# Hybrid decoder trunk: unread products beside MLA's preparations, query rotation through memory, weights in two parts, four merges moved beside GLA's last unit, last tiles loaded into other buffers

**Profile.** How to read it: one execution, slowest core, us unless ns; L and a number is a source line. 1 busy time by engine, 2 the same in 40 slices (tenths; PEclk the granted TensorE clock), 3 DMA queues, 4 the chain that set the end, 5 groups by cost and what they waited for, 6 DMA issues and landing times.

```text
span 1618.5 us, 25503 instructions; the slowest of 8 cores (1608.0 to 1618.5 us)
## 1 busy us (share of the span) xinstructions
PE 1385.8 (86%) x7102; PEld 650.3 (40%) x7240; DVE 842.4 (52%) x1170; ACT 829.4 (51%) x1185; POOL 426.5 (26%) x569
## 2 busy tenths in 40 slices
PE   2776778889777878999999968999999999999983
PEld 1233333434333433344444423444444444444431
DVE  4766555544666543035556542455555555555553
ACT  1264767778546678964455422343434443434432
POOL 2113231312242222121111112233333333333331
PEclk9798999999999999999999968999999999999997
DMA  8441111111210106079511104123131322311211
GB/s 200 67 136 53 63 53 59 53 56 21 92 56 11 43 12 120 11 136 185 141 41 54 40 14 147 67 70 109 56 108 56 119 81 99 108 56 56 64 51 64
DMA packets 44277, 122.62 MB, mean 76 GB/s; under 512 B 7263, under 2 KB 19824, under 8 KB 41072
## 3 DMA queue, kind: packets, MB, share of 16 engines
q1 hardware_dynamic: 27360, 96.89, 18.3%
q0 software_dynamic: 16784, 24.10, 9.1%
HBM read 102.98 MB, written 33.69 MB: 84 GB/s over the span
## 4 chain that ended last, share of the span: by engine, by line
PE 68%; issue 8%; DVE 8%; ACT 7%; POOL 3%; DMA 3%; SPq 2%; DVEq 0%; ACTq 0%; POOLq 0%
PE ps L1221 14%; PE ps L1226 7%; PE ps L1272 7%; PE ps L1246 6%; PE ps L390 6%; PE ps L408 6%; PE ps L302 6%; PE ps L830 5%; SPq L457 2%; PE ps L828 2%; DMA wreg<-w_in 2%; PE ps L1263 1%; ACT pT L605 1%; PE ps L348 1%; PE ps L866 1%
## 5 line engine op out<-in xcount | busy, mean ns | idle before, releaser
L605 ACT ACTIVATE pT<-ps 128x1024 bf16<-128x1024 f32 (+1 forms) x320 | 279.4, 892 | 138.2 <-PE ps L393 57.3
L390 PE MATMUL ps<-qT,kT 96*128 96x512 bf16 (+3 forms) x640 | 187.9, 363 | 36.1 <-ACT pT L605 23.0
L408 PE MATMUL ps<-pT,V 128*128 128x512 bf16 (+3 forms) x613 | 175.5, 360 | 26.1 <-ACT dn L594 12.0
L302 PE MATMUL ps<-hT,wreg 128*128 128x512 bf16 (+1 forms) x622 | 162.3, 395 | 19.3 <-DVE hT L655 8.3
L1402 ACT ACTIVATE sa<-ps 128x512 bf16<-128x512 f32 x128 | 75.8, 593 | 120.7 <-PE ps L1221 70.6
L1272 PE MATMUL ps<-wpg,x1nT 128*128 128x512 bf16 x504 | 117.3, 384 | 9.0 <-ACT x1nT L1422 8.6
L1221 PE MATMUL ps<-hu,wP 128*128 128x512 bf16 x501 | 121.6, 383 | 2.8 <-issue 2.2
L505 POOL TENSOR_TENSOR dn<-dn,sg 128x512 f32<-128x512 f32 x32 | 38.6, 1205 | 321.3 <-ACT dn L597 284.7
L830 PE MATMUL ps<-hTG,wreg 128*128 128x512 bf16 x496 | 117.7, 379 | 4.3 <-DVE qt L1033 3.4
L1221 PE MATMUL ps<-wreg,wP 128*128 128x512 bf16 x497 | 119.3, 379 | 0.8
L1474 DVE TENSOR_TENSOR t<-ps,sa 128x512 bf16<-128x512 f32 x128 | 85.5, 685 | 63.7 <-PE ps L1226 55.5
(11 more groups left out here) (173 smaller groups left out, 2476.8 us busy)
## 6 DMA issues: line engine op xcount, KB each, us to landing
xtP<-x SPq DMA_DIRECT2D x32, 512.0 KB, 4.3
out<-xtP SPq DMA_DIRECT2D x32, 512.0 KB, 2.9
xt<-x SPq DMA_DIRECT2D x16, 512.0 KB, 3.7
hTG<-x SPq DMA_DIRECT2D x16, 512.0 KB, 4.7
hu<-hT SPq DMA_DIRECT2D x8, 1024.0 KB, 3.9
hTG<-hu SPq DMA_DIRECT2D x8, 1024.0 KB, 6.6
hu<-hu SPq DMA_DIRECT2D x4, 2048.0 KB, 9.4
wreg<-hu SPq DMA_DIRECT2D x4, 2048.0 KB, 10.0
```

What stands on the lines that cost most here:

```text
L302: ins = pe.matmul(ps[o][0:width, :], lhsT=w[:, k, col:col + width], rhs=hT[:, k, :], start=k == 0, stop=k == 7)
L390: ins = pe.matmul(ps[o][:, c0:512], lhsT=kT[0:96, 2 * i + hh, T * 128:(T + 1) * 128], rhs=qT[b % 2][0:96, 2 * i + hh, c0:512], start=True, ...
L408: ins = pe.matmul(ps[4 + hh][:, c0:512], lhsT=V[:, T, i, hh:hh + 2, :].rearrange("p a d -> p (a d)"), rhs=pT[f % 3][:, hh, c0:512], start= ...
L605: act.activation(out=pT[f % 3][:, :, c0:512], in_=big[:, score_bank(f):score_bank(f) + 2, c0:512], func=AF.Exp, scale=SCALE).then_inc(*pro ...
```

**Timings so far.**

| what | value |
|---|---|
| time, median of 3 (lowest to highest) | 1627.04 us (1625.25 to 1640.21) |
| the profiled execution's own time | 1620.06 us |
| its span on the slowest core, core 4 | 1618.5 us |
| mean granted TensorE clock, all cores | 0.951 to 0.956 |
| busy: PE, DVE, ACT, POOL | 86%, 52%, 51%, 26% |
| DMA issues of L457 (`qT` from `qr`) | 128, median 589 ns each on the queue |
| `L390` (scores) waiting for DMA `qT<-qr`, whole kernel | 10.9 us, 4 times |
| granted clock, 60 to 70 us / 140 to 150 us | 0.61 / 0.70 |
| granted clock, 460 to 470 us / 500 to 510 us | 0.75 / 0.79 |
| granted clock, 960 to 980 us / 985 to 1020 us | 0.50 / 1.00 |
| PE busy of the 5 us from 965 us on | 2.43 us |
| granted clock, 1580 to 1590 us | 0.72 |

**Reference program.**

```python
h = rmsnorm(x, norm_in_g)
proj = h @ w_in                       # 1024 -> 4784 columns
(cq, ckv, kr, gate_mla, gq, gk, gv, gk_low, gate_gla, merge_a, merge_b) = split_in(proj)
# MLA: 8 heads, 64 + 32 (rotary)
q = (rmsnorm(cq, q_norm_g) @ w_uq);  q_nope, q_rope = split(q);  q_rope = rope(q_rope, positions)
k_nope, v = split(rmsnorm(ckv, kv_norm_g) @ w_ukv);  k_rope = rope(kr, positions)
o_mla = causal_softmax_attention(q_nope, q_rope, k_nope, k_rope, v)
y_a = (o_mla * silu(gate_mla)) @ w_mla_br
# GLA: 4 heads, chunks of 64, decayed state carried over chunks
y_b = (rmsnorm(gla(gq, gk, gv, gk_low)) * silu(gate_gla)) @ w_gla_br
merged = sigmoid(merge_a) * y_a + sigmoid(merge_b) * y_b
x = x + merged @ w_out
e = rmsnorm(p @ w_ple, ple_norm_g)
x = x + sigmoid(rmsnorm(x, ple_gate_norm_g) @ w_ple_gate) * e
return rmsnorm(x, final_norm_g)
```

**Change tried.**

`warm` issues 6, 4 or 2 products (identity by `hT`) into the bank just taken, ahead of units S, X and V of the blocks 0, 1, 2, 5 and 6: 28 for each of these blocks. Nobody reads them; the real product overwrites the bank. The rotated queries are written to a buffer in memory in 2 transfers and read back in 2. The first 640 columns of `w_in` are loaded as 384 and 256 columns, each with its own signal, and the loads of x for block 1 wait for the first part. Slices 0 to 3 of group 0 are merged in the four windows of GLA's unit 8, gate products in bank 1 and branch products in bank 2, with GLA's own rotation of banks cut to one; their sigmoids, multiplications and additions move with them. In pass P the last four tiles have buffers of their own for x and the last two for p, which are loaded earlier; the order of transposes, residuals, norms and final steps of those tiles changes.

```diff
+    rot = nc.dram_tensor("rot", [8, 2, 128, 512], BF16, kind="Internal").ap()
...
+
+                    def warm(b, o, n):
+
+                        if b in (0, 1, 2, 5, 6):
+                            for _ in range(n):
+                                pe.matmul(ps[o][:], lhsT=ident[:], rhs=hT[:, 0, :], start=True, stop=True)
...
-                                    pe.wait_ge(*w_at["wMa"].at(0))
+                                    pe.wait_ge(*w_at["wMl"].at(0))
+                            if u == ("K", 0) and b == 0:
+                                pe.wait_ge(*w_at["wMk"].at(0))
...
                             o = take((b, u), low_ln.at(b, c))
+                            warm(b, o, 6)
...
+                            if kind == "X":
+                                warm(b, o, 4)
...
+                            if kind == "V":
+                                warm(b, o, 2)
...
-                                for h in range(8):
-                                    sp.dma_start(out=qT[b % 2][64 + 16 * r:80 + 16 * r, h, :], in_=qr[16 * h:16 * h + 16, r, :]).then_inc(*q_rope.mark(b, by=16))
+                                sp.dma_start(out=rot[b, r], in_=qr[:, r, :]).then_inc(*q_kept[r].mark(b, by=16))
+                            for r in range(2):
+                                sp.wait_ge(*q_kept[r].at(b))
+                                sp.dma_start(out=qT[b % 2][64 + 16 * r:80 + 16 * r, :, :], in_=rot[b, r].rearrange("(h i) n -> i h n", h=8)).then_inc(*q_rope.mark(b, by=16))
...
                     positions(0)
+                    sp.wait_ge(*w_at["wMl"].at(0))
                     for t in range(4):
                         load(1, t)
...
-                    pool.dma_start(out=wM[:, :, 0:640], in_=wi[:, :, 0:640]).then_inc(*w_at["wMa"].mark(0, by=16))
+                    pool.dma_start(out=wM[:, :, 0:384], in_=wi[:, :, 0:384]).then_inc(*w_at["wMl"].mark(0, by=16))
+                    pool.dma_start(out=wM[:, :, 384:640], in_=wi[:, :, 384:640]).then_inc(*w_at["wMk"].mark(0, by=16))
...
-                        b = rot[0] % 3
+                        b = rot[0] % banks[0]
...
+                            if u == 8:
+                                if t == 0:
+                                    banks[0] = 1
+                                    hold(1)
+                                    hold(2)
+                                opening(pe, t, 0)
...
                             if u:
                                 outputs(n)
                                 states(n)
+                                if u == 8:
+                                    opening(pe, t, 1)
                                 if n:
                                     turn_o(n - 1)
...
                         pool.wait_ge(*o_eps.at(n))
                         pool.tensor_tensor(out=st[c][:, 2, :], in0=st[c][:, 1, :], in1=powg[:, 1, :], op=ALU.pow).then_inc(*o_rs.mark(n))
-
-                def scalar(act):
+                        if u == 7:
+                            opening(pool, 0, t)
...
+                            if u == 8:
+                                opening(act, 0, t, 0)
                             if u:
                                 square(n)
                                 state(n)
+                            if u == 8:
+                                opening(act, 0, t, 1)
                             for w in todo[-1:]:
...
+                            if u == 8:
+                                opening(dve, 0, t, 0)
                             if u:
                                 evac_k(n)
...
                             if u:
                                 state(n)
                                 total(n)
-                                if n:
+                                if n and u < 8:
                                     finish(n - 1)
                                 norm(n)
+                                if u == 8:
+                                    opening(dve, 0, t, 1)
+                                    finish(n - 1)
                             for w in todo[-1:]:
...
+                xt_last = [hu_first[:, 4 * i:4 * i + 4, :].rearrange("p c n -> p (c n)").bitcast(F32) for i in range(NX)]
+                p_last = [wreg[:, 12288 + 256 * i:12544 + 256 * i] for i in range(2)]
+                pT_last = [wreg[:, 12800 + 256 * i:13056 + 256 * i].rearrange("p (c n) -> p c n", c=2) for i in range(2)]
...
+                EARLY = 4
+                sa_first = [[h_first[:, 2 * w + i, :] for i in range(2)] for w in range(2)]
+                tt_first = [[h_first[:, 4 + 2 * w + i, :] for i in range(2)] for w in range(2)]
...
+                def merge_gate(pe, g, m, w, b):
+                    bank["mrg", g, m, w] = b
+                    for k in range(8):
+                        ins = pe.matmul(ps[b][:], lhsT=wP[:, k, w * 1024 + m * 128:w * 1024 + (m + 1) * 128], rhs=hus[g % 2][:, k, :],
+                                        start=k == 0, stop=k == 7)
+                    ins.then_inc(*mrg_ps.mark(g, m, w))
+
+                def merge_branch(pe, g, m, w, b):
+                    bank["y", g, m, w] = b
+                    for c in range(4):
+                        ins = pe.matmul(ps[b][:], lhsT=(wml, wgl_)[w][:, c, m * 128:(m + 1) * 128], rhs=hus[g % 2][:, 8 + 4 * w + c, :],
+                                        start=c == 0, stop=c == 3)
+                    ins.then_inc(*y_ps.mark(g, m, w))
+
+                def early_merge(pe, m, w):
+
+                    if (m, w) == (0, 0):
+                        last(pe, "G_hu0_in", *G_WEIGHTS)
+                    else:
+                        pe.wait_ge(*gated.at(0, m - 1 + w, 1 - w))
+                    merge_gate(pe, 0, m, w, 1)
+                    if (m, w) != (0, 0):
+                        pe.wait_ge(*prod.at(0, m - 1 + w, 1 - w))
+                    merge_branch(pe, 0, m, w, 2)
+
...
-                    last(pe, "G_ub_done", "G_hu0_in", *G_WEIGHTS)
-                    for m in range(8):
+                    for m in range(EARLY, 8):
                         merge(0, m)
+                    last(pe, "G_ub_done")
...
-                    for n in (TAIL, TAIL + 1):
-                        turn_p(n)
-                        residual(n)
+                    turn_p(TAIL)
+                    residual(TAIL)
+                    turn_p(TAIL + 1)
+                    residual(TAIL + 1)
+                    turn_p(TAIL + 2)
+                    turn_p(TAIL + 3)
                     for n in range(TAIL, NT):
                         embed(n)
                         turn_x1(n)
                         if n + 2 < NT:
-                            turn_p(n + 2)
                             residual(n + 2)
                         ple_gate(n)
...
+                        if n == TAIL:
+                            sp.wait_ge(*y_ps.at(6, 7, 1))
+                        elif NX <= n < TAIL:
                             sp.wait_ge(*o_out[n % NX].at(n - NX))
-                        sp.dma_start(out=xt[n % NX][:], in_=x[128 * n:128 * n + 128, :]).then_inc(*x_in[n % NX].mark(n, by=16))
+                        sp.dma_start(out=x_tile(n), in_=x[128 * n:128 * n + 128, :]).then_inc(*x_at(n).mark(n, by=16))
...
-                        if n + 2 < NT:
+                        if n + 2 < TAIL:
                             load(n + 2)
+                        elif n + 2 == TAIL:
+                            for late in range(TAIL, NT):
+                                load(late)
...
-                    load_p(TAIL + 2)
-                    for n in range(TAIL, NT):
-                        if n + 1 < NT:
-                            x1_rsqrt(n + 1)
-                        rsqrt(4, e_sq, e_n, e_rs, n)
-                        if n > TAIL:
-                            rsqrt(8, x2_sq, o_done, x2_rs, n - 1)
-                        elif n == TAIL:
-                            load_p(TAIL + 3)
-                    rsqrt(8, x2_sq, o_done, x2_rs, NT - 1)
+                    x1_rsqrt(TAIL + 1)
+                    rsqrt(4, e_sq, e_n, e_rs, TAIL)
+                    x1_rsqrt(TAIL + 2)
+                    rsqrt(4, e_sq, e_n, e_rs, TAIL + 1)
+                    rsqrt(8, x2_sq, o_done, x2_rs, TAIL)
+                    x1_rsqrt(TAIL + 3)
+                    rsqrt(4, e_sq, e_n, e_rs, TAIL + 2)
+                    rsqrt(8, x2_sq, o_done, x2_rs, TAIL + 1)
+                    rsqrt(4, e_sq, e_n, e_rs, TAIL + 3)
+                    rsqrt(8, x2_sq, o_done, x2_rs, TAIL + 2)
+                    rsqrt(8, x2_sq, o_done, x2_rs, TAIL + 3)
...
-                    final(TAIL - 1)
                     evac_p(TAIL + 1)
                     residual(TAIL + 1)
                     x1_norm(TAIL + 1)
+                    evac_p(TAIL + 2)
+                    evac_p(TAIL + 3)
+                    final(TAIL - 1)
                     for n in range(TAIL, NT):
                         embed(n)
+                        if n + 2 < NT:
```

(67 more changed lines are left out.)

100 lines of the change are left out of this document (53 added, 47 removed).

**Estimate beforehand.** Dense work was taken as TensorE-bound, the stretches changed as latency-bound; 18 + 5 + 8 + 9 - 2 gave 38 us, taken as 35, hence 1592 us, range 1577 to 1610.

**Effect.** Faster: a run takes 3.1% less time than it did.

The changed kernel takes 1578.19 us (median of 4 executions, 1577.66 to 1578.78) against 1626.18 us before; the ratio is 0.9686, with a 95% interval of 0.9633 to 0.9738. The profiled execution took 1578.78 us, that of before 1620.06 us. Kernels are compared mainly by stage, on the median of the 8 cores of each profiled execution ("the median core").

The account below looks back on a forecast made before the run.

Parts of the forecast that it names:

- Merges beside GLA's end: GLA's last unit: four slices of 5.2 us leave the stretch behind GLA, windows lengthen about 1 us each; 18 us saved.
- the slow first products behind GLA: First merge slice behind GLA: its products at half clock, against 1.73 us per gate product at full clock, should go.
- The first weights: Kernel start: first part is 60% of the bytes, so L starts about 6 us earlier, of which 5 us should last.
- The queries' rotation: Block 1: two stores and two loads need about 6 us; block 1 gains 6 us, other blocks 2 us: 8 us.
- The last tiles: Tail: waits of 4.62 us for p and 3.97 us for x both go, new order helps a little: 9 us.
- a little: Tail: the gain expected from the new order, beside the removed waits for p and x; no separate size given.
- The unread products: 140 products, 30 us of TensorE at full clock, counted as 2 us lost.
- half in waits, half paid back by the clock: Of 30 us of unread work, about half falls into waits, the other half is repaid by the clock, at 0.6 to 0.8.
- The sum: Whole kernel: 18 + 5 + 8 + 9 - 2 = 38 us saved.
- The further 3 us: Taken off the 38 us, leaving 35, because latencies freed in pass M partly meet the next wait.
- The start of the sum: The time before the change, 1627.04 us, from which 35 us were taken to reach 1592 us.
- The strongest way to the other side: All 140 unread products on the path at half clock, 0.43 us each, 60 us, outweigh 38 us: 1650 us.

**Why the prediction was right and wrong.**

The direction was right and so were most mechanisms; the size was not. The prediction gave 1592 us, 35 us less than the 1627.04 us it started from; measured were 1578.19 against 1626.18 us, 48 us less. The range began at 1577 us, and the measured ratio applied to 1627.04 us gives 1575.9 us, just below it.

The main cause of the gain is that work and waits were taken out of stretches that a chain of VectorE, GpSimd and transfers bounded, shown by putting each part back alone: four slices of merges moved into the idle TensorE time of GLA's last unit, 18.3 us; the last tiles, 12 us; the opening, 6 us at the first scores. The queries' rotation through memory is worth 10.45 us in attention without the unread products and 3.7 to 6.0 us beside them, which is how much of it they leave. The median core gained 38.65 us in all.

- **Merges beside GLA's end, forecast 18 us.** Right. With all merges put back behind GLA, GLA and the tiles took 18.3 us more. The last unit became 4.9 us longer (63.4 to 68.3 us; forecast about 1 us for each of four windows), one of its inner windows 0.68 us (7.19 to 7.87 us). The forecast that the slow first products behind GLA go came true on four cores, where eight of them now take 1.73 us against 3.37 us before; on the other four they still take about 2.5 us.
- **The first weights, forecast 5 us.** Near. With one transfer again the first scores came 6.0 us later, and the median core ended 3.5 us later between the profiles, about 5 us over all executions. The split exposed the next wait, for the weights of the keys' rotation, 1.2 to 5.5 us on seven cores.
- **The queries' rotation, forecast 8 us.** Wrong as a term of its own. Without the unread products the attention stage fell from 611.0 to 600.55 us with the rotation through memory, 10.45 us; with them the stage took 612.85 us by the 16 direct transfers per block and 606.85 to 609.15 us through memory, 3.7 to 6.0 us. The forecast priced it as if nothing else in the change used the same waits.
- **The last tiles, forecast 9 us.** Too small. With the old tiles put back the stage took 77.7 us instead of 65.5, 12.2 us. The two loads, 4.59 and 4.01 us in that kernel's chain, were read rightly; the rest, put down as "a little", is by subtraction about 3.6 us.
- **The unread products, forecast 2 us lost.** The step that failed most in its reasoning: half in waits, half paid back by the clock. With them alone taken out the attention stage took 8.6 us less, and the median core ended 9.55 us earlier between the profiles and about 7 us over all executions. The 112 products of that stage are 24 us of work at full clock; 8.6 us of it fell into idle time, and about 7 us was paid back by shorter products at a clock that did rise (0.962 to 0.969 on average without them, 0.968 to 0.976 with them). The prediction took the waits as there to be filled while another part of the same change was removing waits: beside the rotation by 16 direct transfers per block the same products took 12.3 us of idle time and cost 1.85 us.
- **The sum.** The terms gave 38 us, and the median core gained 38.65 us. That is luck: by stage the opening gave 7.3 us instead of 5 and the last tiles 12 instead of 9, and attention, with the rotation and the unread products in it, 1.85 us instead of 6. The further 3 us taken off for latencies that meet the next wait were then too much.
- **The start of the sum, the step that put the time outside the range.** The terms were read in a trace of an execution of 1620.06 us, and they were subtracted from 1627.04 us. The measured 48 us are 38.65 us on the median core, 2.6 us by which the slowest core's distance behind the median core shrank (5.05 to 2.5 us), and 6.7 us by which the timed medians differ from the profiled executions (1626.18 against 1620.06 us, 1578.19 against 1578.78 us). Between the profiled executions the difference is 41.3 us. Later executions of the kernel before show where such readings come from: those of 1616.1 to 1620.7 us had no core below a clock of 0.945, and those of 1626.8 to 1636.3 us each had two cores of one die at 0.922 to 0.937, the slower one 12 to 18 us behind the median core. None of the changed kernel's four executions had such a pair, but kernels made from it had (executions of 1595.9, 1601.8 and 1610.3 us, with two cores at 0.951 to 0.957 and the others at 0.969 or more), so the change does not do away with it and part of the 48 us is chance. The clocks of single cores in the executions of 1625.25 to 1627.04 us are not on record, and why two cores fall behind is not shown.
- **The strongest way to the other side**, all unread products on the path at half clock, 60 us, did not happen: they cost under 10 us.

**What to carry to other kernels.**

Parts of a change that fill waits and parts that remove waits must be priced together: here products that nobody reads cost 1.85 us beside a slow transfer and 6 to 9 us once the transfer was quick, and the changed kernel without them is the fastest that was measured (1564.6 and 1565.3 us on the median core against 1570.7 to 1574.8 us). Idle time of an engine is best filled with work that has to be done anyway: four slices of merges in GLA's last windows gained 18.3 us, and the same products unread in the same windows, with GLA on one bank there, lost 4.0 us. Subtract waits that were read in a trace from the time of the traced execution, and compare cores as well as times: the slowest core of the kernel before stood anywhere from 2 to 18 us behind the median core. When one load in a row is made to land earlier, look at once for the next one that is waited for.

**What the hardware showed that was not expected.**

A higher clock came with a longer time, twice. In GLA's last unit the granted clock went from 0.50 to 1.00 with unread products in the windows (and one bank instead of three), and the stage of GLA and group 0 from 327.4 to 329.8 us; in the kernel as a whole the mean clock was 0.968 to 0.976 with the unread products in MLA and 0.962 to 0.969 without, where the kernel is faster.

The changed kernel has two courses on its cores. Four of them need 309.2 us for GLA and group 0 and 520.3 us for the tiles, the others about 307.5 and 518.7 us, 3.3 us apart. Stretches of one core of each kind (busy us of PE, PEld, DVE, ACT, POOL, then clock, DMA share, GB/s), first core 2:

```profile
968.00:972.00 4.00, 4.00 (x13) 1.52 (x12) 0.69 (x1) 0.60 (x1) 0.46 (x1) 0.63 0.32 131
...
988.00:992.00 4.00, 1.74 (x9) 0.77 (x8) 0.89 (x2) 0.60 (x1) 1.15 (x1) 0.93 1.03 313
992.00:996.00 4.00, 3.78 (x13) 1.48 (x12) 0.00 (x0) 0.00 (x0) 0.00 (x0) 0.65 1.02 364
```

then core 3:

```profile
968.00:972.00 4.00, 4.00 (x20) 1.82 (x19) 1.38 (x2) 0.82 (x2) 1.30 (x4) 1.00 0.64 169
...
988.00:992.00 4.00, 3.16 (x15) 1.49 (x16) 0.00 (x0) 0.00 (x0) 0.69 (x1) 1.00 1.03 339
```

Both cores run the same instructions, and TensorE stands idle equally long on both: 2.36 us after GLA's last window and 2.26 us ahead of the first residual. Core 2 loses the clock after each of the two, core 3 keeps 1.00 through both. The kernels made from the changed one split in the same way, with other cores on each side (without the unread products two cores of eight are on the longer course), so that 3.3 us between two kernels in these stages can be this alone. Why a core takes one course or the other is not shown by any run here.
